# Identity products in TensorE's waits: 87 of them in place of 22

## The chip, the cores and the metric

The kernel runs on one core of one Trainium2 chip. The metric is the device time of one execution in microseconds (us); the time of a kernel is the median of its runs.

## What is computed

Two transformer blocks over 256 tokens of width 1024, in float32. In the first: adaLN modulation, sliding-window attention beside a spatial gating unit, a projection back, and a hierarchical mixture of 32 experts (width 512, two per token). The second has two layers: each is adaLN, a mixer (a short convolution and gated linear attention), a layer norm, and a feed-forward part that is dense (width 2816) in layer 0 and a mixture of 8 experts (width 2816, two per token) in layer 1. Cut to what the change touches:

```python
# second block, each layer
u = x * (1 + sc1) + sh1
proj = u @ w_in                       # c_b, c_c, c_h, q, k, v, g, g_low
gk = log_sigmoid(g_low @ gk_w2 + gk_b); gk = maximum(gk / 16, -1)
b = cumsum(gk)                        # in chunks of 64
q_in, k_in, k_out = q * exp(b), k * exp(-b), k * exp(b_last - b)
o = tril(q_in @ k_in.T) @ v + q_in @ states
x = layernorm(ALPHA * x + (1 + g1) * (concat(y_conv, gate(o)) @ w_out))
u = x * (1 + sc2) + sh2
x = layernorm(ALPHA * x + (1 + g2) * (dense(u) if layer == 0 else experts(u)))
```

## The kernel before

The program is written by hand, one instruction stream for each engine, with semaphores between them; the order on an engine is the order in the code. Tokens lie in two tiles of 128 (`TT = 2`). Weights come through `ring`, six slots of 2 MB that SyncE loads and TensorE frees. TensorE writes the eight banks of `ps`: banks 0 to 3 go round for VectorE (`gv_`, semaphores `v_full` and `v_free`), banks 4 to 7 for ScalarE (`ga_`, `a_full` and `a_free`).

TensorE's stream, in order: transposes of the small vectors, the first adaLN products, transposes of the normed tokens (`token_transposes(tok)`), then, once VectorE and ScalarE have written `hT` (`hT_ready`), the first block's projections, attention and gating, `w_o`; the second norm's tokens, transposed likewise; the router (`router`), transposes for the experts' tokens and the counting of slots (`find_slots`, after VectorE's `chosen_by`); the loop over 32 experts in 16 rounds (`first_slots`), closed by four combines for the two tiles. Then for each of the two layers: transposes of x, the remaining adaLN products (layer 0), the gate's narrow product (`glow_w`), q, k and the gate; `features()` once; the cumulative sum of the gate as a product with `chunk_triu` (it waits for `gk_ready`); v; scores, states and outputs (they wait for `gla_in`); w_out. Then `tile_transposes`: the first token tile, identity products, the second tile, which waits for VectorE's norm of it (`x_normed`). Then the dense layer, or router, slots and the loop over 8 experts.

All TensorE products go through the helper `mm` and have line L1828 in the profile; transposes through `tr`, L1836. A float32 product is two records of the array. `keep_busy(n)` multiplies `ident` by itself n times, 128x512 columns each, into the next free bank, whose content nobody reads. Before, it is called with 3 and 5 in the first `find_slots`, with 5 in the second, and with 3 in each of three `tile_transposes` (`FILL = (3, 3)`): 22 products.

Of the kernel before, what the change touches and what calls it, by code (L numbers as in the profile page):

```python
# [128 lines left out]
def build(nc, a, out):  # L129
    with ExitStack() as ctx:  # L130
# [1688 lines left out]
        def _(pe):  # L1819
# [5 lines left out]
            def mm(*args, **kw):  # L1825


                ins = pe.matmul(*args, **kw)  # L1828
                if owed[0]:
                    ins.then_inc(owed_to[0], owed[0])  # L1830
                    owed[0] = 0
                    return None
                return ins
# [13 lines left out]
            def gv_():  # L1847
                if nv[0] >= 4:
                    pe.wait_ge(v_free, nv[0] - 3)
                nv[0] += 1  # L1850
                return (nv[0] - 1) % 4

            def ga_():
                if na[0] >= 4:
                    pe.wait_ge(a_free, na[0] - 3)
                na[0] += 1
                return 4 + (na[0] - 1) % 4

            def keep_busy(n, scalar_bank=False):

                if scalar_bank:
                    pe.wait_ge(a_free, na[0] - 3)
                    bank = 4 + na[0] % 4
                else:
                    pe.wait_ge(v_free, nv[0] - 3)
                    bank = nv[0] % 4
                for _ in range(n):
                    mm(ps[:, bank, :].rearrange("p (a b) -> p a b", a=4), ident[:, :],
                       ident[:, :].unsqueeze(1).to_broadcast([P, 4, P]), start=True, stop=True)
# [10 lines left out]
            def transposes(src, n, rows_, bank, rid=P):  # L1880
                for j in range(n):
                    last = tr(ps[0:P, bank, j * rows_:(j + 1) * rows_], src(j), ident[0:rid, 0:rid])
                return last
# [35 lines left out]
            def ada_turn(m, c, bank, at):  # L1919

                pe.wait_ge(a_free, row_group[m, c])
                for f in range(4):
                    for h in range(2):
                        lo = f * P + h * HALF
                        last = mm(ps[h * HALF:(h + 1) * HALF, bank, at + f:at + f + 1], ada_rows[m, c][:, lo:lo + HALF],
                                  quad_sum[:, :], start=True, stop=True)
                return last
# [13 lines left out]
            def token_transposes(src, x_normed=None):  # L1941
                for t in range(TT):
                    if x_normed is not None:
                        pe.wait_ge(H["x_normed"], x_normed + t)
                    for half, (bank, full) in enumerate(((gv_(), v_full), (ga_(), a_full))):
                        transposes(lambda j: src[:, t, (4 * half + j) * P:(4 * half + j + 1) * P], 4, P, bank)\
                            .then_inc(full, 1)

            def tile_transposes(src, x_normed, n, scalar_bank=False):
                pe.wait_ge(H["x_normed"], x_normed)  # L1950
                for half in range(2):
                    transposes(lambda j: src[:, 0, (4 * half + j) * P:(4 * half + j + 1) * P], 4, P, ga_())\
                        .then_inc(a_full, 1)
                keep_busy(n, scalar_bank)
                pe.wait_ge(H["x_normed"], x_normed + 1)
                for half, (bank, full) in enumerate(((gv_(), v_full), (ga_(), a_full))):
                    transposes(lambda j: src[:, 1, (4 * half + j) * P:(4 * half + j + 1) * P], 4, P, bank)\
                        .then_inc(full, 1)

            def hT_ready(n):  # L1960
                pe.wait_ge(H["hT_ready"], n)
                pe.wait_ge(a_free, na[0])
# [52 lines left out]
            bank = gv_()  # L2015
# [5 lines left out]
            bank = gv_()  # L2021
# [2 lines left out]
            pe.wait_ge(consts_ready, 1)  # L2024
            pe.wait_ge(H["tokens_normed"], 1)
            token_transposes(tok)
            hT_ready(1)

            s = take()
            w = slot(s, KD, CH)  # L2030
            for g in range(2):
                bank = gv_()
# [10 lines left out]
            bank = gv_()  # L2043
# [38 lines left out]
            for t in range(TT):  # L2082
                bank = gv_()
# [4 lines left out]
            bank = gv_()  # L2088
# [6 lines left out]
            for g in range(6):  # L2095
                nh = 4 if g < 2 else 2
                h0 = 4 * g if g < 2 else 2 * (g - 2)
                bank = gv_()
# [17 lines left out]
            for blk in range(2):  # L2116
                pe.wait_ge(H["pT_ready"], 2 + 4 * blk)
                bank = gv_()
# [30 lines left out]
            bank = gv_()  # L2149
            ada_turn(1, 6, bank, 0)  # L2150
            ada_product(1, 8)
            ada_turn(1, 7, bank, 4).then_inc(v_full, 1)
            pe.wait_ge(H["tokens_normed"], 2)
            token_transposes(tok)
            hT_ready(2)
            pe.wait_ge(got_router, 80)

# [115 lines left out]
            def side(q, banks, i, k):  # L2273

                n, same = len(banks), [j for j in range(k) if banks[j] == banks[k]]
                used = same[-1] + n if same else max(j for j in range(k, n) if banks[j] == banks[k])
                pe.wait_ge(q["side_free"], i * n + (used + 1))
                return banks[k]
# [24 lines left out]
            def combine_(q, banks, i, k, width):  # L2303

                for c in range(4):
                    t, half = c // 2, c % 2
                    mm(ps[:, side(q, banks, i, k + c), :], pickT[0:width, t, :], y_slot[0:width, half * CH:(half + 1) * CH],
                       start=True, stop=True).then_inc(q["side_full"], 1)
# [29 lines left out]
            def first_slots(q, at, cap):  # L2338

                width, kf = EPG1 * cap, F1 // P  # L2340
                first_dispatch(q, SIDE1, 5, width)
                with pe.Fori(0, NE1 // 2) as i:
                    pe.wait_ge(q["side_free"], i * 7 + 7)
                    gate_in(q, full_at(at, i, 0), F1, i, 2, 0, cap, 0)
                    up_in(q, full_at(at, i, 1), F1, i, 2, 0, cap, 0)
                    pe.wait_ge(q["y_free"], i + 1)
                    combine_(q, SIDE1, i, 0, width)
                    free()
                    weights_turned(q, SIDE1, i, 4, width)
                    gate_in(q, full_at(at, i, 2), F1, i, 2, 1, cap, cap)  # L2350
                    up_in(q, full_at(at, i, 3), F1, i, 2, 1, cap, cap)
                    free()
                    dispatch(q, SIDE1, i, 5, i + 2, width)
                    rows = [full_at(at, i, 4), full_at(at, i, 5)]
                    pe.wait_ge(q["hid_ready"], i * 2 + 2)
                    for half in range(2):
                        for f in range(kf):
                            for a_ in range(2):
                                last = mm(ps[a_ * cap:(a_ + 1) * cap, 4 + half, :], hid[:, a_, f * cap:(f + 1) * cap],
                                          slot(rows[a_], kf, D)[:, f, half * CH:(half + 1) * CH],  # L2360
                                          start=(f == 0), stop=(f == kf - 1))
                    last.then_inc(ring_free, 2)
                pe.wait_ge(q["y_free"], NE1 // 2 + 1)
                combine_(q, SIDE1, NE1 // 2, 0, width)
                pe.wait_ge(q["side_free"], 7 * (NE1 // 2 + 1) + 4)

            def second_slots(q, cap):
# [112 lines left out]
                with pe.Else():  # L2480
                    second_all(PH[2])

            FILL = (3, 3)

            def find_slots(layer, ne):

# [20 lines left out]
            for layer in range(2):  # L2507
                if layer:
                    tile_transposes(x, 1 + 4 * layer, FILL[1], True)
                else:  # L2510
                    token_transposes(x, 1 + 4 * layer)
                if layer == 0:
                    ada_product(1, 9)
                    bank = gv_()
                    ada_turn(1, 8, bank, 0)
                    ada_product(1, 10)
                    ada_product(1, 11)
                    for c in range(9, ADA_CHUNKS):
                        last = ada_turn(1, c, bank, 4 * (c - 8))
                    last.then_inc(v_full, 1)  # L2520
                hT_ready(3 + 2 * layer)
                pe.wait_ge(got_layer, 64 * (layer + 1))
                feature_major(glow_w, h_rhs, (0,), gv_(), cols=lambda f: 0, m=16).then_inc(v_full, 1)
# [11 lines left out]
                bank = gv_()  # L2535
# [5 lines left out]
                bank = gv_()  # L2541
# [3 lines left out]
                last.then_inc(v_full, 1)  # L2545
                features()

                pe.wait_ge(H["gk_ready"], layer + 1)
                bank = ga_()
                for f in range(2):  # L2550
# [4 lines left out]
                bank = ga_()  # L2555
# [10 lines left out]
                for par in range(2):  # L2566
                    base, bank = DK * par, gv_()
# [7 lines left out]
                for c in range(3):  # L2575
                    bank, rb, t = gv_(), CK * (c % 2), c // 2
# [10 lines left out]
                for par in range(2):  # L2587
                    base, bank = DK * par, gv_()
# [40 lines left out]
                        last.then_inc(a_full, 1)  # L2629
                free(2)  # L2630
                tile_transposes(x, 3 + 4 * layer, FILL[0])
                hT_ready(4 + 2 * layer)
                if layer == 0:
                    pe.wait_ge(H["mix_ready"], 2)
# [63 lines left out]
```

## Time and profile before

| | |
|---|---|
| median of 3 runs | 2060.93 us (2058.56 to 2062.45) |
| profiled execution, its own time | 2059.09 us |
| its span, first to last instruction | 2057.4 us |
| TensorE's array busy | 1957.0 us (95%) |
| weight loads (beside it) | 1570.1 us (76%) |
| VectorE | 649.0 us (32%) |
| ScalarE | 170.3 us (8%) |
| mean granted clock of TensorE | 0.983 |

The granted clock is a share of full speed: 1.00 is 2.4 GHz and 0.50 is 1.2 GHz. A busy share near one says that the array had records in flight, not that they ran at full speed. A time in brackets in a timeline is idle time of that engine ahead of the group, with what ended it.

### The profile page before, as it was taken

What the parts mean: (1) busy time and instruction counts of PE and PEld (TensorE: products, weight loads), DVE (VectorE), ACT (ScalarE), POOL (GpSimd) and SP (SyncE); (2) the same over time, 40 slices, a digit from 0 to 9 for tenths busy, and PEclk for the clock granted to TensorE, in tenths of its full rate; (3) what the DMA queues carried; (4) which work ended last, traced back from release to release, by engine and by line L of the source; (5) the groups of instructions that cost most, each with busy time, mean ns of one, the idle gap of its engine ahead of it and who ended that gap; (6) DMA issues with size and microseconds to landing.
All of it is one profiled execution on the core that took longest, in us unless ns stands there. A gap on an engine that the chain in (4) does not pass through costs nothing.

```text
span 2057.4 us, 68398 instructions
## 1 busy us (share of the span) xinstructions
PE 1957.0 (95%) x31337; PEld 1570.1 (76%) x31337; DVE 649.0 (32%) x1410; ACT 170.3 (8%) x370; POOL 17.2 (1%) x66
## 2 busy tenths in 40 slices
PE   6999999999999989999999999998999999999996
PEld 4787478777877757747776577487999989999894
DVE  5686332322222241154332522530011210111104
ACT  2002010000000001000000110110000000000000
POOL 1000000000000000000000000000000000000000
PEclk9999999999999999999999999999999999999998
DMA  9999559999999995327756733269999999999993
GB/s 350 314 390 331 215 206 406 421 421 424 421 420 424 422 391 208 119 78 280 263 212 231 267 107 123 102 260 398 400 389 414 399 412 415 413 413 403 410 361 118
DMA packets 179139, 656.00 MB, mean 319 GB/s; under 512 B 16212, under 2 KB 20724, under 8 KB 170868
## 3 DMA queue, kind: packets, MB, share of 16 engines
q1 hardware_dynamic: 170528, 647.41, 80.2%
q0 software_dynamic: 1456, 5.24, 0.7%
q10 hardware_dynamic: 7076, 2.20, 0.5%
q8 instruction: 61, 1.00, 0.2%
q14 instruction: 18, 0.15, 0.0%
HBM read 653.76 MB, written 1.05 MB: 318 GB/s over the span
## 4 chain that ended last, share of the span: by engine, by line
PE 90%; DVE 5%; DMA 2%; issue 2%; ACT 0%; DVEq 0%; SPq 0%
PE ps L1828 88%; DMA ring<-in_moe_w_gate_dram 2%; PE ps L1836 1%; DMA ring<-in_w_ada_dram 1%; DVE stat L1103 0%; DVE arena L1497 0%; DVE hT L991 0%; DVE arena L1303 0%; DVE x L1212 0%; DVE tok L978 0%; DVE tok L1211 0%; DVE newton L971 0%; DVE hT L1086 0%; DVE x L1097 0%; DVE arena L1504 0%
## 5 line engine op out<-in xcount | busy, mean ns | idle before, releaser
L1828 PE MATMUL ps<-arena,ring 128*64 128x80 f32 (+2 forms) x25216 | 875.7, 230 | 23.5 <-issue 17.8
L1828 PEld LDWEIGHTS ps<-arena,ring 128*64 128x64 f32 (+1 forms) x25216 | 858.2, 138 | 50.6 <-issue 41.2
L1828 PE MATMUL ps<-hT,ring 128*128 128x256 f32 (+1 forms) x1680 | 359.9, 386 | 4.1 <-DVE stat L995 2.2
L1828 PEld LDWEIGHTS ps<-hT,ring 128*128 128x128 f32 (+1 forms) x1680 | 308.4, 189 | 51.4 <-issue 4.8
L1828 PE MATMUL ps<-ring,arena 128*64 128x512 f32 (+1 forms) x880 | 273.8, 595 | 1.5 <-DVE stat L1736 1.1
L1828 PE MATMUL ps<-arena 128*128 128x128 f32 (+6 forms) x1576 | 212.6, 313 | 14.8 <-DVE arena L1673 5.6
L1828 PEld LDWEIGHTS ps<-ring,arena 128*64 128x64 f32 (+1 forms) x880 | 104.5, 159 | 150.8 <-issue 147.2
L1828 PEld LDWEIGHTS ps<-arena 128*128 128x128 f32 (+4 forms) x1576 | 141.5, 170 | 68.6 <-issue 30.5
L1458 DVE MEMSET ps<- 128x480 f32 x68 | 28.9, 425 | 278.3 <-ACT arena L742 274.0
L1828 PE MATMUL ps<-ring,hT 128*128 128x512 f32 (+2 forms) x256 | 87.6, 500 | 0.0
L1828 PEld LDWEIGHTS ps<-ring,hT 128*128 128x128 f32 x256 | 46.1, 190 | 38.1 <-issue 36.2
L1376 DVE TENSOR_TENSOR arena<-arena,ps 128x256 f32<-128x256 f32 x32 | 13.5, 421 | 179.2 <-PE ps L1828 179.2
L1303 DVE SCALAR_TENSOR_TENSOR arena<-arena,csT 128x512 f32<-128x512 f32 x84 | 63.2, 752 | 3.0
L1060 DVE SCALAR_TENSOR_TENSOR arena<-ring,csT,arena 128x512 f32<-128x512 f32 x84 | 63.2, 752 | 3.0
L1504 DVE COPY arena<-ps 128x320 f32<-128x320 f32 x18 | 8.8, 491 | 154.2 <-PE ps L1828 154.2
L1469 DVE TENSOR_TENSOR arena<-arena,ps 128x480 f32<-128x480 f32 (+1 forms) x32 | 18.2, 609 | 121.6 <-PE ps L1828 120.7
L749 ACT ACTIVATE arena<-arena 128x80 f32<-128x80 f32 x96 | 25.9, 270 | 356.9 <-PE ps L1828 356.9
L1362 DVE TENSOR_TENSOR x<-x,ps 128x512 f32<-128x512 f32 x68 | 46.8, 688 | 18.9 <-PE ps L1828 18.9
L1395 DVE TENSOR_TENSOR arena<-ps,gB 128x512 f32<-128x512 f32 x32 | 20.6, 686 | 101.4 <-PE ps L1828 101.4
L720 ACT ACTIVATE arena<-ps 128x256 f32<-128x256 f32 x32 | 12.3, 384 | 436.5 <-PE ps L1828 436.5
L1354 DVE COPY arena<-ps 128x512 f32<-128x512 f32 x34 | 23.5, 692 | 46.0 <-PE ps L1828 46.0
L1836 PEld LDWEIGHTS ps<-ident,arena 128*128 128x128 f32 (+1 forms) x156 | 17.0, 132 | 22.3 <-issue 15.5
(324 smaller groups left out, 800.9 us busy)
## 6 DMA issues: line engine op xcount, KB each, us to landing
ring<-in_moe_w_gate_dram SPq DMA_DIRECT2D x128, 704.0 KB, 8.0
ring<-in_moe_w_up_dram SPq DMA_DIRECT2D x128, 704.0 KB, 9.2
ring<-in_moe_w_down_dram SPq DMA_DIRECT2D x176, 512.0 KB, 10.4
ring<-in_w_gate_dram SPq DMA_DIRECT2D x32, 2048.0 KB, 15.2
ring<-in_w_up_dram SPq DMA_DIRECT2D x32, 2048.0 KB, 14.5
ring<-in_w_down_dram SPq DMA_DIRECT2D x32, 2048.0 KB, 12.3
ring<-in_w_in_dram SPq DMA_DIRECT2D x19, 2048.0 KB, 14.0
ring<-in_w_ada_dram SPq DMA_DIRECT2D x12, 2048.0 KB, 15.7
```

What stands on the lines that cost most here:

```text
L720: act.activation(silu_g[:, j % 2, 0:n], ps[:, 6, 0:n], ACT.Silu).then_inc(q["silu_done"], 1)
L749: act.activation(x_rows[:, k, :], xT[:, c * KQ + k, 0:CAP2], ACT.Copy).then_inc(rows_ready, 1)
L1060: ins = dve.scalar_tensor_tensor(out=part, in0=src, scalar=csT[:, m, k:k + 1], in1=part, op0=ALU.mult, op1=ALU.add)
L1303: ins = dve.scalar_tensor_tensor(out=part, in0=src, scalar=csT[:, 1, k:k + 1], in1=part, op0=ALU.mult, op1=ALU.add)
L1354: side_free(q, banks, dve.tensor_copy(xT[:, 4 * c:4 * c + 4, 0:width], ps[:, b, 0:4 * width].rearrange("p (a b) -> p a b", a=4)), i, k + c)
L1362: side_free(q, banks, dve.tensor_tensor(dst, dst, ps[:, b, :], ALU.add), i, k + c)
L1376: dve.tensor_tensor(hid[:, j % 2, 0:n], silu_g[:, j % 2, 0:n], ps[:, 7, 0:n], ALU.mult)\
L1395: ins = dve.tensor_tensor(y_slot[0:width, cols], ps[0:width, 4 + half, :], gB[0:width, 1, cols], ALU.mult)
L1458: ins = dve.memset(ps[:, bank + b, 0:n], 0.0)
L1469: dve.tensor_tensor(hid2[:, at:at + n], gated2[:, at:at + n], ps[:, UP_BANK + b, 0:n], ALU.mult)\
L1828: ins = pe.matmul(*args, **kw)
L1836: ins = pe.transpose(*args)
```

## The change

Products of the identity are added. The function `identity_products(bank, n)` is split off from `keep_busy`, and calls are put ahead of the waits for the first norm's `hT`, for the second norm's tokens and their `hT`, at the end of the first experts' loop (12 products) and ahead of layer 0's transposes (4), ahead of layer 1's `hT` (3), ahead of `gk_ready` in both layers (6 each) and ahead of the feed-forward's `hT` in both (3 each); the three `tile_transposes` have 8 in place of 3. In all there are 87 products in place of 22. Nothing else changes, and no other engine's stream.

```diff
+                identity_products(bank, n)
+
+            def identity_products(bank, n):
                 for _ in range(n):
                     mm(ps[:, bank, :].rearrange("p (a b) -> p a b", a=4), ident[:, :],
                        ident[:, :].unsqueeze(1).to_broadcast([P, 4, P]), start=True, stop=True)
@@
             token_transposes(tok)
+            keep_busy(4)
             hT_ready(1)
@@
             ada_turn(1, 7, bank, 4).then_inc(v_full, 1)
+            keep_busy(6)
             pe.wait_ge(H["tokens_normed"], 2)
             token_transposes(tok)
+            keep_busy(3)
             hT_ready(2)
@@
                 combine_(q, SIDE1, NE1 // 2, 0, width)
+                identity_products(6, 12)
                 pe.wait_ge(q["side_free"], 7 * (NE1 // 2 + 1) + 4)
@@
-            FILL = (3, 3)
+            FILL = (8, 8)
@@
                 else:
+                    keep_busy(4)
                     token_transposes(x, 1 + 4 * layer)
@@
+                if layer:
+                    keep_busy(3)
                 hT_ready(3 + 2 * layer)
@@
                 features()
 
+                keep_busy(6)
                 pe.wait_ge(H["gk_ready"], layer + 1)
@@
                 tile_transposes(x, 3 + 4 * layer, FILL[0])
+                keep_busy(3)
                 hT_ready(4 + 2 * layer)
```

On TensorE at the end of the first experts' loop: the products with `arena` are the combines, `ident,x` are layer 0's transposes.

```order
 L1828 MATMUL ps<-arena 128x512 x4
...
+L1828 MATMUL ps<-ident 128x512 x12
...
+L1828 MATMUL ps<-ident 128x512 x4
 L1836 MATMUL ps<-ident,x 128x128 x16
 L1828 MATMUL ps<-ring,csT 32x512 x8
```

Sixteen products now stand between the last combine and the transposes; before, none did. On TensorE in each layer, between the features (`hT,ring`) and the two parts of the gate's cumulative sum:

```order
 L1828 MATMUL ps<-gkw,arena 128x256 x2
 L1828 MATMUL ps<-hT,ring 128x256 x32
+L1828 MATMUL ps<-ident 128x512 x6
 L1828 MATMUL ps<-chunk_triu,arena 128x128 x4
 L1828 MATMUL ps<-arena,chunk_tril 128x256 x2
```

Six products now stand ahead of the sum, which followed the features directly. On TensorE in layer 0, after w_out (`ring,arena`), around the transposes of the two token tiles and the start of the dense layer (`hT,ring`):

```order
 L1828 MATMUL ps<-ring,arena 128x512 x16
 L1836 MATMUL ps<-ident,x 128x128 x8
+L1828 MATMUL ps<-ident 128x512 x8
+L1836 MATMUL ps<-ident,x 128x128 x8
 L1828 MATMUL ps<-ident 128x512 x3
-L1836 MATMUL ps<-ident,x 128x128 x8
 L1828 MATMUL ps<-hT,ring 128x256 x64
```

Between the two tiles stand eight products where three stood, and three more stand behind the second tile.

## Rows read from the trace of the kernel before

**Rows 1.** The page's first part, busy time of each engine, and the core's row.

```profile
PE 1957.0 (95%) x31337; PEld 1570.1 (76%) x31337; DVE 649.0 (32%) x1410; ACT 170.3 (8%) x370; POOL 17.2 (1%) x66
...
core 0: 2057.4 us, clock 0.983
```

**Rows 2.** Windows: stretch and length, array busy (records), granted clock, DMA share, GB/s.

```profile
45.02:48.43 3.41, 3.41 (x19) 0.50 1.07 381
253.24:260.06 6.82, 5.18 (x71) 0.50 1.03 419
761.82:772.06 10.24, 5.97 (x28) 0.50 0.94 346
836.92:843.75 6.83, 6.83 (x44) 0.50 0.85 304
929.08:935.90 6.82, 4.92 (x15) 0.50 0.55 188
1178.25:1185.08 6.83, 5.99 (x15) 0.50 0.82 301
1331.85:1342.09 10.24, 8.37 (x86) 0.50 0.38 155
```

**Rows 3.** Timeline of TensorE: start, length, group, [idle before]; the products after slot counting.

```profile
266.63 4.54 PE L1828 MATMUL ps<-ident 128*128 128x512 f32 x10
```

**Rows 4.** Timeline of TensorE around the first tokens' transposes.

```profile
39.74 1.97 PE L1836 MATMUL ps<-ident,tok 128*128 128x128 f32 x16
43.95 10.32 PE L1828 MATMUL ps<-hT,ring 128*64 128x256 f32 x78 [2.23 <-DVE stat L995]
```

**Rows 5.** Timeline of TensorE around the second norm and the router.

```profile
252.34 2.86 PE L1836 MATMUL ps<-ident,tok 128*128 128x128 f32 x16 [3.11 <-DVE tok L982]
256.85 3.51 PE L1828 MATMUL ps<-w_router,hT 128*64 128x36 f32 x64 [1.64 <-DVE stat L995]
```

**Rows 6.** Timeline of TensorE at the end of the first experts.

```profile
754.93 3.70 PE L1828 MATMUL ps<-arena 128*128 128x512 f32 x8 [1.39 <-DVE arena L1395]
766.09 3.67 PE L1836 MATMUL ps<-ident,x 128*128 128x128 f32 x16 [7.46 <-DVE stat L1626]
769.69 3.07 PE L1828 MATMUL ps<-ring,csT 128*32 128x512 f32 x16
...
773.26 3.64 PE L1828 MATMUL ps<-ring,csT 128*32 128x512 f32 x32
```

**Rows 7.** Timeline of TensorE in layer 0, from the cumulative product to the scores.

```profile
817.77 1.05 PE L1828 MATMUL ps<-chunk_triu,arena 128*128 128x128 f32 x8
...
836.21 4.42 PE L1828 MATMUL ps<-arena 64*128 64x128 f32 x40 [2.78 <-DVE arena L1673]
```

**Rows 8.** Timeline of VectorE there: the gate's last write, and the chain into 836.21.

```profile
809.34 0.43 DVE L1660 TENSOR_SCALAR arena<-arena 128x512 f32<-128x512 f32 x1
...
833.53 0.69 DVE L1667 COPY arena<-ps 128x512 f32<-128x512 f32 x1 [6.24 <-PE ps L1828]
```

**Rows 9.** Timeline of TensorE around layer 0's second token tile.

```profile
923.42 2.74 PE L1828 MATMUL ps<-ident 128*128 128x512 f32 x6
928.54 1.50 PE L1836 MATMUL ps<-ident,x 128*128 128x128 f32 x8 [2.38 <-DVE x L1097]
931.95 8.23 PE L1828 MATMUL ps<-hT,ring 128*128 128x256 f32 x28 [1.91 <-DVE stat L1759]
```

**Rows 10.** Timeline of TensorE around layer 1's second tile and the gate product.

```profile
1171.66 2.74 PE L1828 MATMUL ps<-ident 128*128 128x512 f32 x6
...
1179.09 6.56 PE L1828 MATMUL ps<-hT,glow_w 128*16 128x256 f32 x16 [1.64 <-DVE stat L1090]
```

**Rows 11.** Timeline of TensorE around the second router, and the first slot products.

```profile
1326.95 2.74 PE L1828 MATMUL ps<-ident 128*128 128x512 f32 x6
...
1335.68 3.59 PE L1828 MATMUL ps<-w_router,hT 128*64 128x8 f32 x64 [1.64 <-DVE stat L1090]
...
1348.65 2.44 PE L1828 MATMUL ps<-arena 128*64 128x80 f32 x64 [0.69 <-DVE arena L1447]
```

## The prediction

> **What bounds the kernel now.** I read the page's first part and the row of the core: TensorE's array is busy for 95% of the span, and its mean granted clock is 0.983 [rows 1]. So TensorE sets the end, and what can be won is either idle time on it or time at the low clock. Then I laid windows over the places where the clock falls. It reads 0.50, the lower of the two levels (1.2 GHz instead of 2.4), in eight stretches before the kernel's tail: one of 3.41 us, five of 6.83 us and two of 10.24 us [rows 2] (the fifth of 6.83, from 1239.69, repeats the one from 836.92 in the other layer). That is 58.0 us. The timeline of TensorE then says what stood ahead of each: a wait of some 2 to 7.5 us in which the array had nothing to do [rows 4 to 7, 9]. A wait of 1.39 us was followed by no fall [rows 6]. Last, the timeline of VectorE tells for each wait what was being waited for, and whether that work had itself been waiting for TensorE [rows 8].
>
> A low stretch costs only through the work in it. Identity products ahead of the waited-for work fill the idle time and may keep the clock; but they stand in TensorE's own order, so each microsecond by which they outlast the wait is paid in full.
>
> **The price of one product.** The five products that stand behind the counting of slots are 10 records, 4.54 us from the first start to the last end [rows 3]. The last record's tail overlaps what follows: the starts are 0.43 us apart, so a product takes TensorE 0.86 us at the full clock. Before there are 22 of them, now 87: 65 more, 55.7 us of work on the engine that bounds the kernel. Seven places follow; each is given as the shift of the work behind it.
>
> **First tokens (41.7).** The 16 transposes start at 39.74 and take 1.97 us; the projection starts at 43.95, after 2.23 us idle [rows 4]. Four products take 3.43 us from about 41.56 (the transposes' end less a tail of 0.15 us that overlaps), to 44.99: 1.04 us too long. The low stretch from 45.02 to 48.43 is full of work [rows 2]; half of its 3.41 us comes back, 1.71 us. Net **-0.7 us**.
>
> **Second norm and router (249).** Six products take 5.14 us against 3.11 us of idle before the transposes at 252.34 [rows 5]; idle began at 249.23 and they start a tail earlier, at about 249.1, so the transposes start at 254.25, 1.9 us late. The transposes take 1.97 us at full clock [rows 4] instead of 2.86 [rows 5], three more products (2.57 us) outlast the wait of 1.64 us behind them, and the router starts at 258.8 instead of 256.85. Its 64 short records took 3.51 us, nearly all at the low clock. At the full clock this trace has no router. From below it is half, 1.8 us; from above, the nearest row is 64 records of 128x80 in 2.44 us at the full clock [rows 11]. I take 2.1: the router ends 0.3 to 0.9 us later, **+0.6 us**, and the choice of experts follows it.
>
> **End of the first experts (758.6).** Twelve products and then four stand between the last combine and the transposes, which start at 766.09 after 7.46 us idle [rows 6]. Sixteen products from 758.47 (the combine's end at 758.63 less the tail) take 13.72 us, to 772.19: 6.1 us late. Back come 1.70 us in the transposes (3.67 against 1.97) and 1.15 us in the first adaLN product (3.07 against 1.92: the pair at 773.26 lasts 3.64 us at the full clock [rows 6], half of it and a tail of 0.1). Net 6.1 - 1.70 - 1.15 = **+3.25 us**.
>
> **Ahead of gk, twice (817.8 and 1221.5).** Here the timeline has no idle time at all: the cumulative product at 817.77 starts right behind the features, with no wait before it, and VectorE had written gk by 809.77, eight microseconds earlier [rows 7, 8]. The six products fill nothing: 5.14 us. Nor does the next wait take them up. It is 2.78 us, at 836.21 [rows 7], and VectorE's chain into it starts with a copy at 833.53, for which it had waited 6.24 us on TensorE [rows 8], and ends with L1673 [rows 7]. That chain moves along with TensorE. So does the fall of the clock behind it, which the change leaves unfilled. In layer 1 the same pattern stands once more, with the same 2.78 us. **+5.14 us** each, **+10.3 us**.
>
> **Second tile after each norm, three times (926, 1174, 1330).** At 923.42 three products stand, 2.74 us, then 2.38 us idle, and the transposes start at 928.54 [rows 9]. Eight products end at 923.42 + 6.86 = 930.28, 1.74 us late. Transposes and three more products take 0.98 + 2.57 = 3.55 us; the dense layer starts at 933.85. Before it started at 931.95 at the low clock, which lasted to 935.90 [rows 2, 9]; the 3.95 us there hold 1.98 us of work, as if it had started at 933.92. Net **-0.1 us**. At 1171.66 the same: 6.86 + 3.55 us lead to 1182.07, and the gate product from 1179.09, low until 1185.08, is as far as if started at full clock at 1182.09 [rows 2, 10]. Net **0**. At 1326.95 the router would start at 1337.4 instead of 1335.68 and take 1.8 to 2.4 us instead of 3.59 [rows 11]: it ends 0 to 0.6 us late. The transposes behind it ran at the low clock until 1342.09 [rows 2], 2.8 us, of which at most half, 1.4 us, comes back; I take 0.8, since ScalarE copies their result at its own pace and the search for slots waits for VectorE too. Net **-0.5 us** (between -1.4 and +0.6).
>
> **Sum.** -0.7 + 0.6 + 3.25 + 10.3 - 0.1 + 0 - 0.5 = **+12.8 us**. The profiled execution took 2059.09 us (span 2057.4), 1.8 us under the median of the three runs, 2060.93; against it the sum gives 2071.9, and I move the median by the same amount: **2073.7 us**.
>
> A rule against the row. Row: the two stretches after the experts and after the first tokens hold 5.97 and 3.41 us of array work in 10.24 and 3.41 us [rows 2], so one gives back 2.9 us and the other 1.7. All in all my steps return 15.6 us: 1.7; 0.9 and 1.4 in transposes and router; 2.9; 2.0 and 0.5 in the dense layer and the transposes; 3.0 in the gate product; 0.9, 1.5 and 0.8 at the last place. So 28.4 us of overshoot are paid, 12.8 more. The Trainium skill, page "TensorE: Matmul & The Clock Gate", section Terms, prices it by time alone: the penalty is the throttled time multiplied by (1 - K/N), here one half. By that rule all eight stretches cost 29.0 us, and the six that the change fills (44.4 us) would return 22.2 us and make the sum +6.2 instead of +12.8. The trace's work counts decide, since a stretch in which the array waits can't return half of itself.
>
> **The rivals.**
> *The clock stays up behind the gk places too.* The wait of 2.78 us remains, but shifted in time, and whether a wait is followed by a fall need not repeat: 2.23 us was followed by 3.41 us of low clock, 2.38 us by 6.83. Each of the two low stretches there is full of work, so at most 3.4 us comes back at each: 2067 to 2070 us. Against it: both times it did fall, as it did after those two, which are shorter than 2.78. Chance 0.15.
>
> *The gk products are hidden.* If VectorE's chain into 836.21 were paced by VectorE, the products would eat the 2.78 us idle and hold the clock: 5.14 - 2.78 - 3.4 = -1.0 us each. The sum would be +0.5, and the time 2061 us, no change. The 6.24 us that VectorE idles ahead of the chain, ended by TensorE [rows 8], speak against it. Chance 0.08.
>
> *Faster: real work passes the products.* If TensorE took a transpose whose input is ready ahead of products issued before it, nothing would be paid for overshoot. It decides as soon as less than 15.6 of the 28.4 us of overshoot are paid; with none paid the median is 2060.9 - 15.6 = 2045 us. For it speaks only that weight loads overlap products; against it, every row in the timeline starts in the program's order. Chance 0.04. The same page of the Trainium skill, section "Step-by-step: what each phase is for", says that MATMULs stay in program order and only LDWEIGHTS are pulled ahead, which would rule this rival out.
>
> *Slower still.* The gain at 45 us may be absorbed by later waits on VectorE (+0.7), and the two unfilled stretches may last as long as the longest, 10.24 us, with 1.7 us more each: 2078 us. It is the upper edge of my case.
>
> **How the numbers follow.** The forecast (slower by 8 to 17 us, 2069 to 2078) has 0.73, the lucky clock 0.15, the hidden products 0.08, the passing 0.04. The range for 8 in 10 takes the forecast and most of the lucky clock: 2067 to 2079 us. This kernel's measurement tells about 0.2%, 4.1 us, from no change. Slower by more has 0.87 (the forecast and all but 0.01 of the lucky clock); the hidden products have most of the 0.08 for the same, and 0.05 go to faster, the passing and what is left.
>
> **What the profile afterwards would show.** The span about 2070 us and TensorE's mean clock up to about 0.99; low stretches left only behind the two waits at about 845 and 1255 and in the tail. No idle time before the transposes, the router, the dense layer; instead VectorE's last write lies 2 to 6 us before TensorE reads it. At the gk places 12 records of 128x512 between features and cumulative product, and the 2.78 us idle unchanged behind. I would be wrong if a filled wait still ends in a low stretch, if that idle time shrinks, or if products run at less than 0.86 us.

## The result

Five runs of the changed kernel have a median of 2070.91 us (2069.71 to 2075.86), against 2060.93 us before. The ratio is 1.0057, 95% interval 1.0037 to 1.0077: 10.0 us slower by the medians and 11.7 us by the ratio, where 12.8 us were forecast. The profiled execution took 2070.55 us; its span is 11.4 us longer than the one before. Every ratio here leaves out executions that are over 1.5% above the fastest of their kernel, so it can lie below the ratio of the medians.

The page's first part of the changed kernel and its core's row, which answer to [rows 1]:

```profile
PE 1997.0 (97%) x31467; PEld 1581.9 (76%) x31467; DVE 648.7 (31%) x1410; ACT 169.7 (8%) x370; POOL 17.3 (1%) x66
...
core 0: 2068.8 us, clock 0.994
```

The mean clock rose from 0.983 to 0.994, the array has 130 records more (65 products of two), and the kernel is slower. Both signs of a successful repair are there, a higher clock and a busier array, and neither is time. Windows over the filled places and over the stretches of low clock that are left (columns as in [rows 2]):

```profile
41.79:45.30 3.51, 3.51 (x10) 1.00 1.05 386
248.90:258.60 9.70, 9.70 (x38) 1.00 0.99 409
758.80:776.00 17.20, 17.20 (x65) 1.00 0.78 286
844.37:854.61 10.24, 9.69 (x51) 0.50 0.59 207
933.50:943.80 10.30, 10.30 (x32) 1.00 0.57 204
1181.40:1191.80 10.40, 10.40 (x33) 1.00 0.98 350
1252.00:1262.00 10.00, 7.12 (x61) 1.00 0.42 144
1338.90:1353.20 14.30, 14.30 (x112) 1.00 0.58 221
1356.37:1359.78 3.41, 3.41 (x6) 0.50 0.00 0
```

In every filled place the clock reads 1.00 and no idle time is left. (The wait of 2.78 us ahead of the scores is not filled in this kernel.) It is low behind the scores' wait of layer 0, for longer than before; behind the same wait in layer 1 it stayed up; and it is low in one new place, at 1356.37.

The timeline of TensorE in the changed kernel at the end of the first experts, around the gk place, at layer 0's second token tile, and ahead of the loop over the second experts:

```profile
755.30 3.70 PE L1828 MATMUL ps<-arena 128*128 128x512 f32 x8 [1.39 <-DVE arena L1395]
758.83 13.90 PE L1828 MATMUL ps<-ident 128*128 128x512 f32 x32
772.57 1.91 PE L1836 MATMUL ps<-ident,x 128*128 128x128 f32 x16
774.41 1.92 PE L1828 MATMUL ps<-ring,csT 128*32 128x512 f32 x16
...
821.34 5.31 PE L1828 MATMUL ps<-ident 128*128 128x512 f32 x12
826.49 1.05 PE L1828 MATMUL ps<-chunk_triu,arena 128*128 128x128 f32 x8
...
844.92 4.99 PE L1828 MATMUL ps<-arena 64*128 64x128 f32 x40 [2.78 <-DVE arena L1673]
...
933.49 7.03 PE L1828 MATMUL ps<-ident 128*128 128x512 f32 x16
940.36 1.04 PE L1836 MATMUL ps<-ident,x 128*128 128x128 f32 x8
941.23 2.74 PE L1828 MATMUL ps<-ident 128*128 128x512 f32 x6
943.81 8.36 PE L1828 MATMUL ps<-hT,ring 128*128 128x256 f32 x38
...
1354.27 0.39 PE L1828 MATMUL ps<-chosen_by,strict 128*128 128x8 f32 x2 [1.02 <-DVE chosen_by L1786]
...
1355.40 6.23 PE L1828 MATMUL ps<-ident 128*128 128x512 f32 x10
```

The sixteen products reach from 758.83 to 772.57; before, the transposes began at 766.09 [rows 6]. At the gk place twelve records fill nothing, and the wait ahead of the scores is 2.78 us, to the hundredth what it was [rows 7]. The timeline of VectorE in the changed kernel, at the gate's last write, into the scores' wait and at the norm of the second tile:

```profile
812.90 0.43 DVE L1660 TENSOR_SCALAR arena<-arena 128x512 f32<-128x512 f32 x1
...
835.31 0.69 DVE L1667 COPY arena<-ps 128x512 f32<-128x512 f32 x1 [13.08 <-PE ps L1828]
842.25 0.69 DVE L1667 COPY arena<-ps 128x512 f32<-128x512 f32 x1 [6.24 <-PE ps L1828]
...
937.74 0.81 DVE L1097 TENSOR_SCALAR x<-x,stat 128x1024 f32<-128x1024 f32 x1
```

VectorE finished gk at 813.33; the product that reads it starts at 826.49. It then idles 13.08 us where it idled 7.93 before, so it is VectorE that waits for the six products. The row from the timeline of VectorE in the kernel before:

```profile
826.60 0.69 DVE L1667 COPY arena<-ps 128x512 f32<-128x512 f32 x1 [7.93 <-PE ps L1828]
```

And VectorE finished the second tile of layer 0 at 938.55, 1.8 us before TensorE looks at it.

Laying the same group's start in both profiles side by side gives each place its own price. A row's own share is its shift less the shift of the row above, so it holds all that lies between the two; the forecast beside it is for the same stretch:

| group | before | after | shift | the place's own | forecast |
|---|---|---|---|---|---|
| `ada_row` turn ahead of the first tokens | 38.40 | 38.64 | +0.24 | | |
| `rowB` turn ahead of the second norm | 248.60 | 248.29 | -0.31 | -0.55 | -0.7 |
| first slot count | 265.49 | 265.74 | +0.25 | +0.56 | +0.6 |
| first combine after the first experts | 754.93 | 755.30 | +0.37 | | |
| gate product, layer 0 | 778.33 | 781.89 | +3.56 | +3.19 | +3.25 |
| cumulative sum, layer 0 | 817.77 | 826.49 | +8.72 | +5.16 | +5.14 |
| products between tiles, layer 0 | 923.42 | 933.49 | +10.07 | +1.35 | 0 |
| the same, layer 1's first norm | 1171.66 | 1181.35 | +9.69 | -0.38 | -0.1 |
| cumulative sum, layer 1 | 1221.47 | 1236.36 | +14.89 | +5.20 | +5.14 |
| the same, layer 1's second norm | 1326.95 | 1338.90 | +11.95 | -2.94 | 0 |
| loop over the second experts | 1351.81 | 1364.72 | +12.91 | +0.96 | -0.5 |
| last transposes of x | 2035.95 | 2047.67 | +11.72 | -1.19 | 0 |

### The profile page after: what moved, and what is told of

Read it like the earlier page. It is cut to its first block, busy times and chain, and to the rows that moved or that the text cites. A ratio compares the mean times of both kernels' runs of the same rounds, so it can differ in the third digit from the quotient of the medians.

```text
span 2068.8 us, 68658 instructions
## 1 busy us (share of the span) xinstructions
PE 1997.0 (97%) x31467; PEld 1581.9 (76%) x31467; DVE 648.7 (31%) x1410; ACT 169.7 (8%) x370; POOL 17.3 (1%) x66
## 3 DMA queue, kind: packets, MB, share of 16 engines
q8 instruction: 62, 1.02, 0.2%
## 4 chain that ended last, share of the span: by engine, by line
PE 92%; DMA 3%; DVE 3%; issue 2%; DVEq 0%; SPq 0%; ACT 0%
PE ps L1828 91%; DMA ring<-in_moe_w_gate_dram 3%; PE ps L1836 1%; DMA ring<-in_w_ada_dram 1%; DVE arena L1497 0%; DVE arena L1303 0%; DVE arena L1504 0%; DVE arena L1177 0%; DVE x L1512 0%; DVE stat L1103 0%; DVE x L1809 0%; SPq L399 0%; DVE arena L1735 0%; DVE arena L1667 0%; DVE arena L1155 0%
## 5 line engine op out<-in xcount | busy, mean ns | idle before, releaser
L1828 PE MATMUL ps<-ident 128*128 128x512 f32 x174 | 79.1, 605 | 0.0
L1828 PEld LDWEIGHTS ps<-ident 128*128 128x128 f32 x174 | 32.7, 194 | 36.1 <-issue 36.0
```

## The experiments

Each was timed against the kernel before on the same chip in the same session. There were three such sessions, in which the kernel before had medians of 2062.71 (experiments 1 to 4), 2058.24 (5 to 7 and 10) and 2059.09 us (8, 9 and 11). The changed kernel was measured apart from them. So kernels of different sessions are compared by their ratios, whose intervals are some 5 to 6 us wide on either side where two are subtracted, or by the rows of their profiles.

**1. Without the gk products.**

```diff
-                keep_busy(6)
                 pe.wait_ge(H["gk_ready"], layer + 1)
```

> The changed kernel without its two groups of six products ahead of the gate's cumulative sum. Theory of the sum (these products fill no wait and are paid in full): 10.3 us less than the changed kernel, so 2060.6 us in the median, no change against the kernel before; what remains is +2.5 us, of which the end of the first experts has 3.25. Rival (the products there are hidden by VectorE's chain, and the loss comes from all places alike): at most 2 us less than the changed kernel, 2069 us or more. In the trace the wait ahead of the scores is 2.78 us under the first theory and over 2.78 under the second.

Median 2064.47 us against 2062.71, ratio 1.0013 (0.9998 to 1.0028). Against the changed kernel's 1.0057 that is 0.0044, 9.1 us, of the 10.3 expected; by the two intervals it is uncertain by some 5 us. The scores' wait is 2.78 us in its profile too, as the forecast's theory had it. The rival (at most 2 us) falls.

**2. The gk products alone**, added to the kernel before.

> The kernel before with only the two groups of six products ahead of the gate's cumulative sum. Theory of the sum: +10.3 us, 2071 us in the median, within 3.5 us for each stretch of low clock behind the scores' wait that comes or stays away. Rival (hidden products): the wait of 2.78 us ahead of the scores shrinks or goes, and the time is between 2059 and 2062 us.

Median 2068.04 us against 2062.71, ratio 1.0032 (1.0015 to 1.0049): 6.6 us, between 3 and 10. The sign is sure; the 10.3 us expected lie just outside the interval. The rows of its profile have them: from the gate's narrow product to the cumulative sum it takes 20.13 us in layer 0 (804.28 to 824.41) and 20.12 in layer 1 (1211.46 to 1231.58), 5.16 and 5.14 more than in the kernel before. Again the wait is 2.78 us, which the rival excluded.

**3. The end of the first experts alone**: twelve and four products added to the kernel before.

> The kernel before with only the twelve and four products at the end of the first experts. Theory of the sum: the transposes start 6.1 us late, 2.85 us come back from the work that ran at the low clock, +3.25 us, 2064 us in the median, which is near what five rounds can tell; the trace is to show no low stretch between 755 and 785 us and no idle time. Rival (keeping the clock is worth half of the 10.24 us that were low there): +1.0 us, 2062 us.

Median 2096.07 us, ratio 1.0115 (1.0064 to 1.0166), and its runs spread from 2071 to 2111. Locally the forecast held: from the first combine to the gate product it takes 26.60 us (755.52 to 782.12), 3.2 more than the 23.40 of the kernel before. The rival, by which half of the 10.24 us at the low clock come back, had +1.0 us there and falls. The other 20 to 30 us lie 700 us further on, in the loop over the second experts. The timeline of TensorE there, and the page's row of the queue that loads instructions:

```profile
1513.39 0.41 PE L1836 MATMUL ps<-ident,arena 128*80 128x128 f32 x2
1520.90 7.33 PE L1828 MATMUL ps<-arena,ring 128*64 128x80 f32 x156 [7.10 <-issue]
```

```profile
q8 instruction: 88, 1.44, 0.3%
```

With nothing to wait for that the profile shows, TensorE stops three times in this execution, for 7.10, 6.64 and 7.24 us, and around each stop its clock is low for 6.8 to 10.2 us. There are 88 packets of instructions where the kernel before has 61 and the changed kernel 62:

```profile
q8 instruction: 62, 1.02, 0.2%
```

This needed experiments of its own (7 to 9).

**4. Products cut to the waits**, none ahead of gk, three ahead of the scores.

```diff
             token_transposes(tok)
-            keep_busy(4)
+            keep_busy(2)
@@
-            keep_busy(6)
+            keep_busy(3)
             pe.wait_ge(H["tokens_normed"], 2)
@@
-                identity_products(6, 12)
+                identity_products(6, 8)
@@
-            FILL = (8, 8)
+            FILL = (5, 5)
@@
-                    keep_busy(4)
                     token_transposes(x, 1 + 4 * layer)
@@
-                    keep_busy(3)
+                    keep_busy(2)
                 hT_ready(3 + 2 * layer)
@@
-                keep_busy(6)
                 pe.wait_ge(H["gk_ready"], layer + 1)
@@
+                keep_busy(3)
                 pe.wait_ge(H["gla_in"], layer + 1)
@@
-                keep_busy(3)
+                keep_busy(2)
                 hT_ready(4 + 2 * layer)
```

> The products cut to each wait's length as the trace of the kernel before has it (2, 3 and 3, 8, then 5 and 2 in each layer's places), none ahead of the gate's cumulative sum, and 3 ahead of the scores, where the wait of 2.78 us is. Theory of the sum: almost no overshoot is paid, all 15.6 us of slow work come back and up to 3.4 us behind each scores' wait: 2060.9 - 22 = 2039 us, and in the trace at most one low stretch before the tail. Rival (the clock falls again where idle time of 0.7 us is left in a wait, or the products must fill a wait whole): 2050 us or more, with low stretches behind the filled waits.

Median 2041.55 us, ratio 0.9914 (0.9887 to 0.9941): 17.7 us faster than the kernel before by the ratio and 21.2 by the medians, the lowest ratio of this study, and some 29 us under the changed one (1.0057 less 0.9914). The timeline of TensorE at the end of the first experts and at the scores:

```profile
762.15 7.03 PE L1828 MATMUL ps<-ident 128*128 128x512 f32 x16
769.77 1.97 PE L1836 MATMUL ps<-ident,x 128*128 128x128 f32 x16 [0.59 <-DVE stat L1626]
...
834.37 2.74 PE L1828 MATMUL ps<-ident 128*128 128x512 f32 x6
837.31 2.73 PE L1828 MATMUL ps<-arena 64*128 64x128 f32 x40 [0.21 <-DVE arena L1673]
```

A wait need not be filled to the end: 0.59 us idle remain and the clock holds. The scores' 40 records take 2.73 us where they took 4.42 in the kernel before and 4.99 in the changed one. But this kernel's profile has four stretches of 3.41 us at the low clock ahead of its last 12 us, at 32, 165, 175 and 1411 us, that the kernel before does not have, so the expected "at most one" missed.

**5. The gk products added to kernel 4.**

> The kernel with products cut to the waits' lengths, plus the two groups of six ahead of the gate's cumulative sum, where no wait is. Its own spread is small, so it shows their price more clearly than the noisy kernel before did (+6.6 us there where 10.3 were expected, with a clock stretch less in the profile). Theory of the sum: +10.3 us against the sized kernel, 2052 us. Rival (hidden, or worth less since they hold the clock): +2 to +6 us.

Median 2051.56 us, ratio 0.9963 (0.9950 to 0.9976). Less kernel 4's 0.9914 that is 10.1 us, uncertain by some 6 us, since the two stand in different sessions. The profiles are the cleaner measure. In layer 0, from the gate's narrow product to the cumulative sum, it takes 20.12 us (799.34 to 819.46) against 14.98 in kernel 4 (803.90 to 818.88). In layer 1, from the features to the sum, it takes 19.07 us (1200.73 to 1219.80) against 13.92 (1200.12 to 1214.04). That is 5.14 and 5.15 us, 10.3 together as expected; the rival (2 to 6 us) falls by these rows.

**6. Sixteen products at the end of the first experts in kernel 4**, instead of eight.

> The sized kernel with sixteen products at the end of the first experts in place of eight. Theory of the sum: eight more of 0.86 us less the 0.6 us of idle time that the sized kernel leaves there, +6.3 us against the sized kernel, 2048 us. Rival (something else than overshoot made the kernel with these products alone so slow, 2096 us): well over 2055 us.

Median 2051.09 us, ratio 0.9972 (0.9960 to 0.9983), which is 11.9 us over kernel 4's ratio, uncertain by some 6 us. From the first combine to the transposes it takes 17.27 us (752.00 to 769.27) against 11.15 in kernel 4 (758.62 to 769.77): 6.1 us, where 6.3 were expected. The profiled executions' spans differ by 5.2 us. So overshoot explains 6 us, and what the timed runs show beyond it is within their uncertainty. The kernel has 62 packets of instructions and no pause over 2.8 us in the loop: sixteen products at this place don't bring the pauses by themselves.

**7. Kernel 3 with two products more**, in the first tokens' wait.

> The kernel before with the sixteen products at the end of the first experts, and two more in the wait for the first tokens, which are hidden in it and return 1.7 us there. The kernel with the sixteen alone lost some 28 us in three pauses of 7 us within the loop over the second experts, each beside extra packets on the queue that loads instructions (88 in place of 61). Theory (the pauses come from where the loop's code happens to lie, which two more instructions ahead of it move): they may go, 61 to 62 packets, 2062 us. Rival (they come from the sixteen products themselves, by what they do to the clock or the order): they stay, 2090 us or more.

Median 2094.77 us, ratio 1.0103 (1.0066 to 1.0140), with 97 packets and four pauses of 6.7 to 8.1 us in the loop. Two products more don't remove them.

**8. Sixteen products elsewhere**: the kernel before with two in the first tokens' wait, three and three around the second norm, `FILL = (5, 5)` and two ahead of layer 1's gate product.

> The kernel before with sixteen products more, none of them at the end of the first experts: two in the first tokens' wait, three and three around the second norm, two more in each of the three waits between tiles, two ahead of layer 1's gate product. All are hidden in waits. If the three or four pauses of 7 us in the loop over the second experts come from how many instructions stand ahead of the loop (16 and 18 more had them; none, 12, 34, 42, 46, 53 and 65 more had not), they appear here too: 2075 us or more, some 90 packets on the queue that loads instructions. If they come from the products at the end of the first experts, they don't: 61 to 62 packets and about 2048 us.

Median 2063.1 us over twelve runs that spread from 2051.5 to 2081.6, ratio 1.0022 (0.9995 to 1.0049). The packets and one of its two pauses:

```profile
q8 instruction: 79, 1.29, 0.3%
```

```profile
1937.54 0.41 PE L1836 MATMUL ps<-ident,arena 128*80 128x128 f32 x2
1945.04 1.99 PE L1828 MATMUL ps<-arena,ring 128*64 128x80 f32 x25 [7.09 <-issue]
```

The pauses stand without any product at the end of the first experts. So they don't need those products. (The expected time, 2075 us, was too high; the execution in the profile had two pauses, not three or four.)

**9. Kernel 3 and kernel 8 together**, 32 products more.

> The sixteen products of the kernel before plus the sixteen at the end of the first experts, 32 more instructions ahead of the loop. If the number decides, the pauses are gone (62 packets) and the time is 2048 + 3 = 2051 us. If the products at the end of the first experts cause them, 2080 us or more.

Median 2054.11 us (2047.5 to 2058.4), ratio 0.9969 (0.9953 to 0.9985), 62 packets, and no pause over 1.9 us in the loop. With the sixteen products back at the end of the first experts, and with sixteen more, the pauses are gone. So no one place makes them. How many products stand ahead of the loop sorts all the kernels, though not in one direction: few and many are well, 16 and 18 are not. The time at which the loop begins does not sort them: it begins at 1344.20 us in kernel 8 and 1352.81 in kernel 3, with pauses, and at 1343.92 in kernel 5 and 1351.81 in the kernel before, without.

**10. Transposes in place of products**, seven for each, in kernel 4.

```diff
-                for _ in range(n):
-                    mm(ps[:, bank, :].rearrange("p (a b) -> p a b", a=4), ident[:, :],
-                       ident[:, :].unsqueeze(1).to_broadcast([P, 4, P]), start=True, stop=True)
+                for i in range(7 * n):
+                    tr(ps[:, bank, (i % 4) * P:(i % 4 + 1) * P], ident[:, :], ident[:, :])
```

> The sized kernel with seven transposes of the identity (0.12 us each) in place of each product, so that the same waits are filled for the same time. If it is TensorE's being busy that holds the clock, 2042 us as with products and no low stretch behind the filled waits. If transposes don't count for the clock, it falls behind the filled waits as before, with 15 to 22 us lost: 2057 to 2063 us, and the low stretches are back at about 255, 765, 935, 1185 and 1335 us.

Median 2046.88 us, ratio 0.9943 (0.9931 to 0.9956), some 6 us over kernel 4 by the ratios and far from 2057. The clock reads 1.00 behind the first tokens' wait, behind those of the second norm, behind the scores' wait in both layers and behind all three second tiles. Of its low stretches only one lies at a filled place, from about 769.2, at the end of the first experts:

```profile
759.34 6.28 PE L1836 MATMUL ps<-ident 128*128 128x128 f32 x56
769.87 3.25 PE L1836 MATMUL ps<-ident,x 128*128 128x128 f32 x16 [4.25 <-issue]
```

The 56 transposes are followed by 4.25 us in which nothing is waited for, which puts the next group 2.9 us later than the 7.46 us of [rows 6] would. Where that comes from wasn't tried. Where the transposes did fill the wait, they held the clock.

**11. One product more in four short waits of kernel 4** (0.81, 1.24, 1.13 and 1.02 us).

> The sized kernel with one product more in each of four short waits (0.81, 1.24 and 1.13 us in the attention, 1.02 us ahead of layer 1's slot counting). The low stretches of 3.41 us that its profile shows behind 165 and 175 us should go, and at most 0.05 us is overshoot: 1 to 3 us less than the sized kernel, 2039 us. Rival (those stretches come from short products at narrow shapes, not from the waits): no change.

Median 2044.18 us, ratio 0.9924 (0.9902 to 0.9946): no gain over kernel 4. The stretches at 165 and 175 us are gone in its profile, but others stand at 1348 and 2007 us. That they are gone doesn't show that the products removed them: the profile of the kernel before has the same short waits there (0.81, 1.24 and 1.13 us), unfilled, and no low stretch behind them either. Single stretches of 3.41 us come and go from one profile to the next, and one is worth at most 1.7 us.

## Why the prediction held, and where it didn't

**The sum.** Its largest term, 10.3 us for products where no wait is, measured 10.30 us in the two profiles, from the gate's narrow product to the cumulative sum (5.16 in layer 0, 5.14 in layer 1), 9.1 us by experiment 1 and 10.3 us in the rows of experiment 5. The overshoot at the end of the first experts measured 3.19 us for 3.25. The price of a product, 0.86 us, holds: in layer 0 that stretch is 20.13 us (806.36 to 826.49) where it was 14.97. The order-passing rival is excluded by the same rows, and so are the hidden products.

**The even exchanges.** At the tiles I forecast that 8 and 3 products lose in overshoot what the clock returns. The profile has -0.38 us for layer 0's, from its first product to that of the next norm, and +0.06 us for layer 1's, up to the gate's narrow product; and the dense layer starts 3.45 us behind the transposes for the 3.55 forecast.

**The clock behind the scores' wait was a coin, as I had it, but I tossed it once for both.** I had a case in which it falls both times and one in which it never does. It fell in layer 0, for 10.24 us in place of 6.83 (+1.35 us), and stayed up in layer 1 (-2.94 us). Together -1.6 us, on which the forecast's sum had nothing. The loop over the second experts gave another -1.2 us, which nothing in the change explains. That the sum of 12.8 us comes within 1.1 us of the 11.7 in the last row is in part luck: these two and the miss that follows, of the other sign, cancel in part.

**The missed step is the last place.** I gave -0.5 us (between -1.4 and +0.6) to the second router and slot counting; it measured +0.96. The router took 2.04 us, inside my bounds, and the transposes behind it gained 1.4 us, my upper bound, where I took 0.8. But TensorE now came to `chosen_by` 1.02 us before VectorE had it, where before it had arrived with it, and behind that short wait the clock fell under the five products: 6.23 us for 4.54. I had reckoned a wait of about a microsecond as harmless, from the 1.39 us of [rows 6]. It can be either. Kernels 4 and 5 have the same wait of 1.02 us ahead of the same products, which take 4.54 us there at the higher clock; in experiments 1 and 6 they take 6.23 and 6.24 us. From the start of the count to the loop it takes 8.76 us in kernel 4 (1329.39 to 1338.15) and 10.45 here (1354.27 to 1364.72). So without the fall the place would have had -0.7 us, inside my range. This fall, too, was a coin, worth 1.7 us, and the step that failed is that I gave it no chance.

The products behind the wait in kernel 4:

```profile
1329.39 0.39 PE L1828 MATMUL ps<-chosen_by,strict 128*128 128x8 f32 x2 [1.02 <-DVE chosen_by L1786]
...
1330.53 4.54 PE L1828 MATMUL ps<-ident 128*128 128x512 f32 x10
```

**Half of the time, or half of the work.** I had let a low stretch return half of the array's work in it, and not half of its time. The Trainium skill, "TensorE: Matmul & The Clock Gate", section Terms, goes by the time: the penalty is about the throttled time multiplied by (1 - K/N). By that rule the estimate for the sum was +6.2 us. The spans give +11.4, and the lower end of the interval, 1.0037, is 7.6 us. The end of the first experts shows it by itself: 6.1 us too long less half of 10.24 would be +1.0 us, and the rows have +3.19 here and +3.2 in experiment 3. Here the trace does not agree with the rule. Experiment 4 can't tell the two apart: with 13.66 us more refilled behind the scores the Trainium skill's rule gives an estimate of 29.0 us back and my steps gave 22; 17.7 came back by the ratio and 21.2 by the medians (2062.71 less 2041.55). But its own four new low stretches, which neither count has, would take up to 6.8 us of this by that rule.

**Not foreseen:** that the kernel with part of the change can be 25 us slower than with all of it (2096.07 against 2070.91 in the medians).

## What to carry to other kernels

Fill a wait to a little under its measured length (kernel 4 left 0.2 to 0.7 us idle), and not past it: filling is work in the program's order, and ahead of an operand that was long ready it is paid in full. Find the waits in the timeline before placing anything: here the products stood ahead of `gk_ready`, where no wait was, and not ahead of `gla_in`, 18 us behind, where one of 2.78 us was. A higher mean clock and a busier engine show that the filling worked, not that it paid; read the shift of the same group between the two profiles.

## What the runs showed of the hardware

**Kernels that differ in how much code stands ahead of a long loop can differ by 1% within it.** With 16 or 18 products more on TensorE (experiments 3, 7 and 8) the queue that loads instructions moved 79 to 97 packets and TensorE paused 6.6 to 8.1 us, two to four times, in the loop over the second experts. With 0, 12, 32, 34, 38, 42, 46, 53 and 65 more it moved 61 or 62 and the pauses were absent; with the transposes of experiment 10 it moved 64, without such a pause in the loop. The extra packets lie in the loop: from 1350 to 2040 us there are 18 in the kernel before, and 42, 51 and 34 in experiments 3, 7 and 8, with three, four and two pauses. That is some eight more for each pause. It makes it likely that code is loaded again; that was not shown by itself, and neither why 16 and 18 products do it, nor why some executions have fewer pauses. Whoever removes one part of a change to weigh it should look at this row first, since a verdict can come from there.

**Transposes held TensorE's clock** in seven of eight filled places (granted clock 1.00 behind them), and behind the eighth stood a pause of 4.25 us (experiment 10).

**A fall is neither certain nor fixed in length.** The same wait of 2.78 us was followed by 3.41 us (layer 1 in experiment 3), 6.83 and 10.24 us of low clock and by none; the same wait of 1.02 us by 3.41 us and by none.
